# Layer 1's convolution, SiLU and rope placed behind each product of the input projection, and modulation products by column groups

**Trace summary.** The page is one execution under the profiler, slowest core; times in us unless marked ns, Lnnn a source line. Parts: engine busy times, 40 slices in busy tenths (PEclk is TensorE's granted clock), DMA queues, the critical chain, the costliest instruction groups (busy, mean ns, idle before and its releaser), DMA issues. The chain is left out here.

```text
span 2297.0 us, 25308 instructions
## 1 busy us (share of the span) xinstructions
PE 2018.5 (88%) x8843; PEld 1232.5 (54%) x8843; DVE 650.7 (28%) x1251; ACT 356.7 (16%) x661; POOL 300.4 (13%) x433
## 2 busy tenths in 40 slices
PE   7879799986999999999976998666689999999995
PEld 1134246453666666666644443343466666666672
DVE  0010655147111111111145005564621111111114
ACT  0020632030111111111122001400101111111111
POOL 0020000001221111212101000030122122221210
PEclk9989997988999999999986998878789999999997
DMA  7831340125799999999956323201479999999984
GB/s 245 290 141 55 110 147 1 37 92 221 279 417 408 397 385 397 390 376 385 370 240 223 110 73 136 103 1 37 162 280 381 386 393 370 391 369 365 390 344 180
DMA packets 143277, 578.72 MB, mean 252 GB/s; under 512 B 31348, under 2 KB 36808, under 8 KB 91000
## 3 DMA queue, kind: packets, MB, share of 16 engines
q1 hardware_dynamic: 115480, 527.54, 58.6%
q0 software_dynamic: 27648, 50.39, 5.8%
q10 hardware_dynamic: 96, 0.10, 0.0%
HBM read 573.65 MB, written 54.62 MB: 274 GB/s over the span
## 5 line engine op out<-in xcount | busy, mean ns | idle before, releaser
L1034 PE MATMUL B<-con,R 128*128 128x128 f32 (+1 forms) x1235 | 205.9, 302 | 82.0 <-DVE R L1483 23.1
L1034 PEld LDWEIGHTS B<-con,R 128*128 128x128 f32 (+1 forms) x1235 | 177.5, 193 | 181.6 <-issue 128.4
L1030 PE MATMUL B<-wg,R 128*128 128x256 f32 x1024 | 247.7, 398 | 27.9 <-DMA wu<-in_w_e_up 25.0
L1923 DVE TENSOR_TENSOR R<-R,B 128x256 f32<-128x256 f32 x96 | 40.4, 421 | 680.8 <-ACT R L1002 680.8
L1030 PEld LDWEIGHTS B<-wg,R 128*128 128x128 f32 x1024 | 200.2, 201 | 59.1 <-issue 28.8
L1030 PE MATMUL B<-hT,stream 128*128 128x512 f32 (+1 forms) x592 | 227.5, 545 | 4.5 <-DVEq L326 3.2
L1030 PE MATMUL B<-wu,R 128*128 128x256 f32 x1024 | 231.5, 379 | 0.0
L1030 PE MATMUL B<-wd,R 128*128 128x512 f32 x512 | 230.5, 593 | 0.0
L1394 PE MATMUL B<-stream,R 128*64 128x256 f32 x2048 | 228.1, 381 | 0.0
L1030 PE MATMUL B<-stream,csT 128*2 128x512 f32 x384 | 177.2, 619 | 38.2 <-DMA stream<-in_w_mod 29.0
L760 POOL DMA_INDIRECT y_rows<-R,sca_i x96 | 97.7, 1018 | 851.6 <-DVE R L1917 839.6
(11 more groups left out here) (211 smaller groups left out, 1651.5 us busy)
## 6 DMA issues: line engine op xcount, KB each, us to landing
wg<-in_w_e_gate SPq DMA_DIRECT2D x64, 1024.0 KB, 10.3
wu<-in_w_e_up SPq DMA_DIRECT2D x64, 1024.0 KB, 19.8
wd<-in_w_e_down SPq DMA_DIRECT2D x64, 1024.0 KB, 21.7
stream<-in_w_e_gate SPq DMA_DIRECT2D x64, 1024.0 KB, 11.1
stream<-in_w_e_up SPq DMA_DIRECT2D x64, 1024.0 KB, 20.4
hT<-in_w_e_down SPq DMA_DIRECT2D x64, 1024.0 KB, 15.6
stream<-in_w_mod SPq DMA_DIRECT2D x24, 2048.0 KB, 8.7
R<-y_rows SPq DMA_DIRECT2D x24, 1024.0 KB, 7.8
```

The source lines that it names most:

```text
L1030: ins = pe.matmul(out, lhsT, rhs, start=(start and n == 0), stop=(n == len(pairs) - 1))
L1034: return pe.transpose(out, in_, C["ident"][0:n, 0:n])
L1923: dve.tensor_tensor(act_[:, slot, :], sg[:, slot, :], B[2 + slot][:, DE:2 * DE], ALU.mult).then_inc(S("act_ready"), 1)
```

**Starting point.**

| | us |
|---|---|
| median of 3 runs (2293.36 to 2297.54) | 2294.83 |
| profiled execution's own time | 2298.84 |
| its span | 2297.0 |
| PE busy | 2018.5 (88%) |
| DVE busy | 650.7 (28%) |
| ACT busy | 356.7 (16%) |
| POOL busy | 300.4 (13%) |
| PE busy between 1245 and 1392 us (layer 1's projection) | 143.95 |
| mean granted TensorE clock of the span, as a share | 0.923 |

**Reference program.**

```python
ml = (cs @ w_mod[l] + b_mod[l])[:, None, :]      # cs = silu(c), (1, 1024); w_mod[l] is (1024, 6144)
mc = ccs @ w_mod[l] + b_mod[l]                   # the same for the context: two rows in all
sh1, sc1, g1, sh2, sc2, g2 = jnp.split(ml, N_MOD, axis=-1)
hl = modulate(rms_norm(x, g_mix[l]), sh1, sc1)
...
# layer 1's mixer
q_l, z_l, k_l, v_l, xbc_l, dt_l = jnp.split(hl @ w_in, CD_SPLITS, axis=-1)   # 3088 columns
k_c, v_c, xbc_c, dt_c = jnp.split(hc @ w_in[:, CD_CTX_START:], CD_CTX_SPLITS, axis=-1)
q_l, k_l = rope_qk(q_l), rope_qk(k_l)            # x1*cos - x2*sin, x1*sin + x2*cos
u = jax.nn.silu(dwconv_centred(xbc, conv_w, conv_b))   # 4 taps, 1024 channels, latent and context
# then differential attention over q, k, v, a state-space scan over u and dt, gated by silu(z)
```

**Patch.** Layer 1: the columns are taken in the order xbc, q, k, dt, v, z. VectorE does the convolution of a channel group one product later and the rope of a q or k group two products later, ScalarE the SiLU; stage conv1 is gone. The swap matmuls share bank 5, one behind each product, and the banks of the projection are five instead of eight. The convolution's result goes to the first expert weight buffer (wg) instead of hT. Modulation blocks 7 to 11 are loaded into the buffers wu and wd and computed after products 9, 11, 14, 17 and 19. They, the dt product and layer 0's twelve blocks are computed as four partial products in four groups of 32 output partitions, with silu(c) and the dt weights padded with zeros to 32 columns, and a matmul against a 0/1 matrix ("fold") adds the four groups. Layer 0's loop stores each row without waiting for the receipt until the stage buffer is used again, and x and ctx are loaded ahead of the last two blocks instead of behind them.

```diff
-        ("mod", "norm1", "proj", "conv", "attn", "ssd", "out"))]
+        ("mod", "norm1", "proj", "attn", "ssd", "out"))]
...
+    put("fold", a % 32 == np.arange(2)[None, :])
+    put("fold_dt", a % 32 == np.arange(16)[None, :])
...
+        uC = wg[:].rearrange("p a b c -> p (a b c)").rearrange("p (c t) -> p c t", t=T)
+        mod1_w = [w[:].rearrange("p a b c -> p (a b c)").rearrange("p (k n) -> p k n", n=512) for w in (wu, wd)]
...
-        proj1 = ([("q", 0, m) for m in range(4)] + [("z", 1, t) for t in range(NL)]
-                 + [("k", 2, m) for m in range(4)] + [("v", 3, t) for t in range(NT)]
-                 + [("xbc", 4, m) for m in range(4)] + [("xbc", 5, 4 + m) for m in range(4)]
-                 + [("dt", None, 0)])
+        proj1 = ([("xbc", 0, m) for m in range(4)] + [("xbc", 1, 4 + m) for m in range(4)]
+                 + [("q", 2, m) for m in range(4)] + [("k", 3, m) for m in range(4)] + [("dt", None, 0)]
+                 + [("v", 4, t) for t in range(NT)] + [("z", 5, t) for t in range(NL)])
+        IN1_COLUMNS = (4, 5, 0, 2, 3, 1)
+
+        FIRST_Q, DT, FIRST_Z = 8, 16, 21
+        MOD1_AT = {9: 7, 11: 8, 14: 9, 17: 10, 19: 11}
+
+        def moved_by_act(n):
+
+            return n % 2 == 0 or n >= FIRST_Z
+
+        def moved_before(n):
+
+            m = sum(1 for x in range(n + 1) if moved_by_act(x))
+            return ("proj_act", 7 + m) if moved_by_act(n) else ("proj_dve", 7 + n + 1 - m)
 
...
+            def load_mod1_late(j):
+
+                sp.wait_ge(S("mod1_mm"), j - 1)
+                sp.dma_start(mod1_w[j % 2], a["w_mod"][1].rearrange("(p k) n -> p k n", k=KD)[:, :, j * 512:j * 512 + 512]).then_inc(S(f"mod1_ld{j % 2}"), 16)
...
-                    with sp.Fori(1, 6) as i:
+                    with sp.Fori(1, 5) as i:
                         for j in range(2):
                             load_block(i * 2 + j, j, w_mod[:, :, bass.ds(i * 1024 + j * 512, 512)])
                     sp.dma_start(X[:, 0:NL, :], a["x"][0].rearrange("(t p) d -> p t d", p=P)).then_inc(S("ld_x"), 16)
                     sp.dma_start(X[:, NL:NT, :], a["ctx"][0].rearrange("(t p) d -> p t d", p=P)).then_inc(S("ld_x"), 16)
+                    for j in range(2):
+                        load_block(10 + j, j, w_mod[:, :, 5120 + j * 512:5632 + j * 512])
...
-                    load_block(s, s % 2, w_in[:, :, n * 512:n * 512 + width], width)
+                    c = n if l == 0 else IN1_COLUMNS[n]
+                    load_block(s, s % 2, w_in[:, :, c * 512:c * 512 + width], width)
...
-                            sp.dma_start(dtw, w_in[:, :, 3072:3088]).then_inc(S("ld_dtw"), 16)
+                            sp.wait_ge(S("pads_zeroed"), 4)
+                            sp.dma_start(dtw[:, :, 0:16], w_in[:, :, 3072:3088]).then_inc(S("ld_dtw"), 16)
+                            load_mod1_late(7)
+                            load_mod1_late(8)
+                    if l and n == 4:
+                        load_mod1_late(9)
+                        load_mod1_late(10)
...
-                    for j in MOD1_CONV:
-                        load_mod1(j)
+                    load_mod1_late(11)
...
+            def mod0_pair(i):
                 for j in range(2):
 
                     act.wait_ge(S("stream_free"), i * 2 + (j + 3))
-                    act.activation(mod_stage, B[j][0:2, :], ACT.Copy).then_inc(S("mod_moved"), 1)
+                    act.activation(mod_parts[:, j, :], B[j][:, :], ACT.Copy).then_inc(S("mod_staged"), 1)
+                    act.wait_ge(S("mod_folded"), i * 2 + (j + 1))
+                    wait(act, "mod_stored", i * 32 + j * 16)
+                    act.activation(mod_stage, B[2 + j][0:2, :], ACT.Copy).then_inc(S("mod_moved"), 1)
                     act.wait_ge(S("mod_moved"), i * 2 + (j + 3))
-                    act.dma_start(mod_dram[0, :, bass.ds(i * 1024 + j * 512, 512)], mod_stage).then_inc(S("mod_stored"), 16)
-                    act.wait_ge(S("mod_stored"), i * 32 + (j * 16 + 16))
+                    if isinstance(i, int):
+                        col = slice(i * 1024 + j * 512, i * 1024 + j * 512 + 512)
+                    else:
+                        col = bass.ds(i * 1024 + j * 512, 512)
+                    act.dma_start(mod_dram[0, :, col], mod_stage).then_inc(S("mod_stored"), 16)
+
+            mod0_pair(0)
+            with act.Fori(1, 6) as i:
+                mod0_pair(i)
...
-                    for n in range(0, len(proj1), 2):
-                        act.wait_ge(S("proj"), 14 + n + 1)
-                        dst, src = proj1_move(n)
-                        link(act.activation(dst, src, ACT.Copy), "proj_act")
+
+                    def mod1_parts_out(j):
+                        act.wait_ge(S("mod1_mm"), j + 1)
+                        act.activation(mod1_parts, B[6][:, :], ACT.Copy).then_inc(S("mod_staged"), 1)
+
+                    def mod1_row_out(j):
+                        act.wait_ge(S("mod_folded"), 12 + j - 6)
+                        act.wait_ge(S("mod_stored"), 16 * (12 + j))
+                        act.activation(mod_stage, B[7][0:2, :], ACT.Copy).then_inc(S("mod_moved"), 1)
+                        act.wait_ge(S("mod_moved"), 2 + 12 + j + 1)
+                        act.dma_start(mod_dram[1, :, j * 512:j * 512 + 512], mod_stage).then_inc(S("mod_stored"), 16)
+
+                    for n in range(len(proj1)):
+                        if moved_by_act(n):
+                            act.wait_ge(S("proj"), 14 + n + 1)
+                            dst, src = proj1_move(n)
+                            link(act.activation(dst, src, ACT.Silu if n >= FIRST_Z else ACT.Copy), "proj_act")
+                        if 2 <= n < 2 + 8:
+                            act.wait_ge(S("conv"), 4 + n - 2 + 1)
+                            link(act.activation(uC[:, n - 2, :], uC[:, n - 2, :], ACT.Silu))
+                        if n - 1 in MOD1_AT:
+                            mod1_row_out(MOD1_AT[n - 1])
+                        if n in MOD1_AT:
+                            mod1_parts_out(MOD1_AT[n])
+                        if n == FIRST_Z - 1:
+                            act.wait_ge(S("scalars_in"), 3)
+                            link(act.activation(dta[:], dta[:], ACT.Exp, scale=-1.0))
+                            link(act.activation(alog, alog, ACT.Exp))
+                            link(act.activation(lamc[:, 0:2], lamc[:, 0:2], ACT.Exp))
+                            link(act.activation(dta[:], dta[:], ACT.Ln, bias=1.0), "scalars_ln")
                     end_stage(act, "proj1")
-
-                    for c in range(8):
-                        act.wait_ge(S("conv"), 4 + c + 1)
-                        link(act.activation(hT[:, c, :], hT[:, c, :], ACT.Silu))
-                        if c % 2:
-                            store_mod1(MOD1_CONV[c // 2])
-                    link(act.activation(zC, zC, ACT.Silu))
-                    store_mod1(MOD1_CONV[4])
-                    act.wait_ge(S("dt_in"), 1)
-                    link(act.activation(dta[:], dta[:], ACT.Exp, scale=-1.0))
-                    link(act.activation(alog, alog, ACT.Exp))
-                    link(act.activation(lamc[:, 0:2], lamc[:, 0:2], ACT.Exp))
-                    link(act.activation(dta[:], dta[:], ACT.Ln, bias=1.0), "dt_ln")
-                    end_stage(act, "conv1")
...
+            pe.wait_ge(S("ld_con"), 16)
...
+                            for h in range(2):
+                                for g in range(4):
+                                    ins = pe.matmul(B[j][32 * g:32 * g + 32, :], csT[:, 4 * h + g, :], stream[:, j, 4 * h + g, :],
+                                                    start=(h == 0), stop=(h == 1))
+                            ins.then_inc(S("stream_free"), 1)
+                            pe.wait_ge(S("mod_staged"), i * 2 + (j + 1))
+
                             pe.wait_ge(S("mod_moved"), i * 2 + (j + 1))
-                            product(B[j][0:2, :], [(csT[:, k, :], stream[:, j, k, :]) for k in range(KD)]).then_inc(S("stream_free"), 1)
+                            pe.matmul(B[2 + j][0:2, :], C["fold"], mod_parts[:, j, :], start=True, stop=True).then_inc(S("mod_folded"), 1)
...
+                    def swap(i):
+                        pe.wait_ge(S(moved_before(FIRST_Q + i)[0]), moved_before(FIRST_Q + i)[1])
+                        wait(pe, "rope", i, 5)
+                        src = qC[:, i, :] if i < 4 else kC[:, i - 4, 0:SEQ]
+                        pe.matmul(B[5][:, 0:SEQ], C["swap"], src, start=True, stop=True).then_inc(S("swapped"), 1)
+
+                    def four_parts(bank, lhsT, rhs):
+                        for h in range(2):
+                            for g in range(4):
+                                ins = pe.matmul(bank[32 * g:32 * g + 32, :], lhsT[:, 4 * h + g, :], rhs[:, 4 * h + g, :],
+                                                start=(h == 0), stop=(h == 1))
+                        return ins
+
```

(137 more changed lines are left out.)

19 lines of the change are left out of this document (11 added, 8 removed).

**Forecast.** Bounds taken: TensorE in layer 1's projection, then a separate stage behind it; in layer 0 late-freed buffers, DMA engines at 0.73. Gains of 35 and 24 us, 59 in sum, minus 2 for a lower clock: 2238 us, range 2220 to 2264.

**Outcome.** Change in run time: -2.2%.

The changed kernel takes 2244.47 us (median of 4 runs, 2241.1 to 2245.11) against 2294.43 us before: ratio 0.9781, 95% interval 0.9765 to 0.9796, 50 us less. The profiled execution takes 2245.11 us, its span is 2243.3 us; the profiled execution of the kernel before took 2298.84 us (span 2297.0), some 4 us above that kernel's median, so the two traces lie 53.7 us apart.

The account below looks back on a forecast made before the run.

Parts of the forecast that it names:

- Layer 1, forecast 35 us: Layer 1: the 59.3 us stage and 10.1 us dt product go; swaps, blocks, dt, stalls and tail come back, leaving 35 us.
- the blocks with folds: Layer 1's projection: five modulation blocks as four column groups, about 2 us each side by side, fold 0.9, together 15 us.
- the swaps: Layer 1's projection: eight swap matmuls now run on TensorE there and cost 5.6 us.
- the tail: Layer 1: 2 us of tail taken off the gain.
- The waits for the shared swap bank: Layer 1: each swap waits 1.4 us for the rope before, four of eight also for a copy; 9 us of stalls.
- Layer 0, forecast 24 us: Layer 0's modulation stage: faster loads, a shorter tail and no wait for the store's receipt give 24 us.
- near 88: Layer 0: with DMA engines kept busy at 347 GB/s, 28 MB need 82 us; last product starts near 88, not 105.7.
- The tail behind the start of the last product: Layer 0: short product saves 5 us, squares not waiting for the store's receipt 3 more; two folds and copies cost 2.
- The groups in layer 0, priced at 8 us should they run one after another: Layer 0: if column groups run one after another, about 8 us are lost; with layer 1's loss, 2273 us.
- The price of 27 us for the same in layer 1: Layer 1: if column groups run one after another, some 27 us are lost; with layer 0's loss, 2273 us.
- A projection that begins at a lower clock, 2 us forecast: A projection may begin at a lower granted clock, which takes 2 us off the summed gain.
- The way to slower, 1.2 GHz all through layer 1's projection: Layer 1: short groups and stalls drop the clock, 133 us projection comes near twice that, about 2350 us; slower 0.03.

**Why the prediction was right, and the steps that were off.**

The forecast was 2238 us (2220 to 2264), 57 us less than before; measured were 2244.5 us, 50 less. The main cause of the outcome is the four column groups in which the modulation products now run. With the groups taken away in layer 1's five blocks alone the kernel took 2273.8 us, 29 more than the change, and in layer 0's twelve alone 2266.8 us, 22 more: together as much as the whole gain. Both of these kept the fold, which the plain products of before did not need. Less the cost of the folds the groups are worth some 25 us in layer 1's blocks (30.8 of the stage less five folds of 1.0) and nearly 5 more in dt (10.1 to 5.4). In layer 0 the kernel with one group ended that stage later (139.6 us) than the kernel before (135.6), so nothing is gained there without the groups.

This was measured by taking the groups out of the changed kernel, where TensorE sets the end of layer 1's projection. In the old stage VectorE was busy for 34.7 of the 59.3 us, so shorter products alone could have saved 24.6 us there at the very most; how much of the gain the groups would bring without the move no run shows.

- **Layer 1, forecast 35 us, in the trace 36.4 (33.3 in a repeat): right in the sum, with terms off both ways.** The stage behind the projection (59.3 us) and the plain dt product (10.1) were to go, and swaps, short groups, folds, dt's groups and waits to come. From start to start in the trace, the blocks with folds took 14 us (15 forecast), the swaps some 4.5 (5.6), the tail 0.8 (2), and dt 5.4 (3): thirteen of its passes took 3.36 us behind a wait, 2.27 where the wait was gone. The waits for the shared swap bank were 9.0 us, as forecast, though at the 1.4 us that the prediction gave each of eight they would be 11; in fact four of 2.05 to 2.33 us came, each behind a copy and a rope, and the other swaps did not wait. That TensorE sets the end there, so that each of its microseconds counts, was shown from both sides: longer blocks made the stage 30.8 us longer, and a second swap bank, which removes the four waits, made it 10.6 us shorter and the kernel 2231.0 us.
- **What the move by itself is worth: little.** With the five blocks in one column group but everything else moved, the stage took 197.2 us against 202.8 before. Some 5 of those 197.2 are folds, and dt's groups save nearly 5 there, so by this estimate the move gives some 6 us. TensorE was busy for 43.1 of the old stage's 59.3 us, so at most 16 us could be hidden, and the shared bank gave 9 of those back.
- **Layer 0, forecast 24 us; measured 19.0 in the pair of traces, and with that stage alone put back 14 to 17 by the ratios and 9 by the medians: the step that was too large.** The prediction put the last product "near 88" us, at the end of its load, from 28 MB at the 347 GB/s of DMA engines that are kept busy (81 us by that division, where it had 82). It came at 93.0 us. The mechanism held for the loads (buffers freed after 1.9 to 3.6 us instead of 7.0, DMA share from 0.73 to 0.95; with one group it fell back to 0.74), and they were nearly as fast as foreseen: 28.6 MB had gone over by 90 us, and the share fell from 0.98 to 0.59 behind that. What the step left out is that the last product waits for the block before it; the sum had 2 us for two folds and copies. That block's load had landed at 87.7 us, and its product, copy and fold then took 5.2 us at half clock. The tail behind the start of the last product was foreseen at 6 us less and is 6.3 less (29.9 to 23.6). The trace before was also a slow example: with layer 0's stage put back alone, the same stage ended 5 us sooner (130.5 for 135.6 us), its last product starting 1.9 us sooner and running 7.03 instead of 8.69 us.
- **The groups in layer 0, priced at 8 us should they run one after another: far too little.** With one column group there the kernel took 22 us more. TensorE then needed 8.6 us per block, as product, copy and fold come one after another, and the last product started at 112.9 us. The price of 27 us for the same in layer 1 was near the 29 measured.
- **A projection that begins at a lower clock, 2 us forecast: it did not come.** The granted clock fell to 0.72 in layer 0's modulation stage, and the projection behind it ran at full clock from its start (1.00 from 115 us on). What the low clock costs in the modulation stage stays open. Filler matmuls brought its mean to 0.95 and the stage ended at 116.0 us, as without them (116.1), but the eleventh block's product, behind a wait of 5.18 us, ran at half clock with the fillers too.
- **The way to slower, 1.2 GHz all through layer 1's projection:** its granted clock was 0.99.

The Trainium skill, TensorE: Matmul & The Clock Gate, section "Why this matters for your kernels", gives 2.38 times for three column groups of 32 with 512 columns. No run here has three groups. The Trainium skill, TensorEngine Tiling (Array Packing), section "Theoretical Speedup", puts four at up to 4 times. This case's trace agrees: 7.03 us fell to 1.92, 3.7 times, at full clock.

**What to carry to other kernels.**

Before moving work off a stage, read how much of that stage the limiting engine is busy itself: only the rest can be hidden, and here it was 16 of 59 us. Products with two useful output rows ran 3.7 times faster as four partial sums in four column groups, at the price of a copy and a fold of 1.0 us. Where such a product holds a load buffer, its length sets the load rate, so check the DMA share as well as TensorE's time. The last load is not the end of such a stage: add what the block before still has to do when it lands. When work is threaded between products, give each tile that another engine empties two banks: the single bank's waits were 9 us, beside the 36 that all of layer 1's changes brought.

**What the runs showed of the hardware.**

These are the middle of layer 1's scan in the kernel before and after the change, the same VectorE work (the row ends with granted clock, DMA share and GB/s):

```profile
1537.30:1567.40 30.10, 17.47 (x80) 11.70 (x80) 21.20 (x43) 3.15 (x5) 7.07 (x6) 0.87 0.00 1
```

```profile
1481.30:1514.00 32.70, 20.41 (x80) 14.15 (x80) 21.21 (x43) 3.15 (x5) 7.07 (x6) 0.76 0.00 0
```

The clock was 0.76 instead of 0.87 and the stretch 2.6 us longer, with no instruction changed but the buffer that one operand lies in. But the repeat of the change needed 31.2 us for it at a clock of 0.80, and from the attention's first matmul to the end it took 844.9 us, where the first trace took 847.9 and the kernel before 845.9. So the 2 us by which the end moved less than the attention's start are within what executions of one kernel differ by, and no run isolates the stretch or shows that the buffer matters.

A wait of 2.3 us ahead of TensorE's next short matmuls was now and then followed by a lower clock: behind the same wait the groups of block 10 took 3.64 us in the repeated run and 1.92 in the first. So a wait can cost more than its own length, and two executions of one kernel differ in it: layer 1's stage took 169.6 us in the repeat and 166.4 in the first.

Two executions of layer 0's plain stage, one in the kernel before and one where that stage alone was put back, differed by 5 us (135.6 and 130.5) with the same blocks and the same two buffers. A part's worth read from one pair of traces carries that uncertainty, and here ratios and medians of a few executions left it no smaller: 9 to 19 us.
